# A gated conv/pool macaron decoder step on eight cores: first FFN begun on x*(1+scale), with the shift as a bias

## The diff under test

`setup` now runs only the conditioning blocks 2 and 3, which hold the scale (the host's reordering of columns is dropped), and a scaled operand `hpre` = x*(1+scale) is made, four chunks behind each of them. The first weight block of the FFN is loaded in its two halves (channels 0 to 3, 4 to 7), and its matmuls are issued in the same two halves on `hpre`. Hidden chunks 0 to 3 are computed on `hpre` and copied from PSUM to SBUF (`early_keep`). Blocks 0 and 1, with the shift, are loaded past the ring into `VS` and run before hidden chunk 3. 64 matmuls of 17 columns give the product of the shift with the same weights (`shift_bias`), which `finish_early` adds to the four kept chunks from the hooks of hidden chunks 4 to 7. `h_shifted` makes the full `hA`, used from hidden chunk 4. The rest of the conditioning blocks stand at other places: five in `ffn_in` of group a, four in its `ffn_out`, three in `ffn_in` of group b, two in the second FFN as before. x comes in 8 DMAs on two queues instead of 4 on one.

```diff
@@ -341,9 +341,9 @@
         def P3(ap, g):
             return ap.rearrange("p (t n) -> p t n", n=g.NB)
 
-        def mm(outs, lhs, rhs, nk, order=None, mid=None):
+        def mm(outs, lhs, rhs, nk, order=None, mid=None, i0=0, i1=None):
             order = list(range(nk)) if order is None else list(order)
-            for i, k in enumerate(order):
+            for i, k in list(enumerate(order))[i0:i1]:
                 lt, rt = lhs(k), rhs(k)
                 if mid is not None and i == nk // 2:
                     mid()
@@ -363,11 +363,15 @@
         def wblock(src, n=SLOT, key=()):
             s = rctr[0] % NSLOT
             rctr[0] += 1
+            for h in range(2):
+                whalf(s, src, n, h, key)
+            return s
+
+        def whalf(s, src, n, h, key=()):
             m = (n // 256) * 128
-            for h, (a, z) in enumerate(((0, m), (m, n))):
-                dst = ring[:, s, a:z]
-                dma("pool", "w%d%d" % (s, h), [(dst, src[:, a:z])], list(key), [dst], max_dma_last_dim=8192)
-            return s
+            a, z = ((0, m), (m, n))[h]
+            dst = ring[:, s, a:z]
+            dma("pool", "w%d%d" % (s, h), [(dst, src[:, a:z])], list(key), [dst], max_dma_last_dim=8192)
 
         def sl(s, kn, cw):
             return ring[:, s, 0:kn * cw].rearrange("p (k n) -> p k n", n=cw)
@@ -406,10 +410,16 @@
 
         gate_f = {2: 0.5 / ALPHA, 5: 0.5 / ALPHA, 8: 0.5 / ALPHA}
 
-        def ada_block(i):
-            s = wblock(w_ada[i])
+        def ada_load(i):
+            w = VS[:, i * SLOT:(i + 1) * SLOT]
+            dma("pool", "s_a%d" % i, [(w, w_ada[i])], [], [w], max_dma_last_dim=8192)
+            return w
+
+        def ada_block(i, w=None):
+            if w is None:
+                w = ring[:, wblock(w_ada[i]), :]
             bank = 6 + (i % 2)
-            v = sl(s, KC, 512)
+            v = w.rearrange("p (k n) -> p k n", n=512)
 
             def fn(e):
                 ins = None
@@ -418,9 +428,8 @@
                         ins = e.matmul(ps[:, bank, m * 17:(m + 1) * 17], v[:, k, m * 128:(m + 1) * 128], cT[:, k, :],
                                        start=(k == 0), stop=(k == KC - 1))
                 return ins
-            S.add("pe", fn, reads=[ring[:, s, :], cT[:, :, :]], writes=[ps[:, bank, 0:68]])
-            pieces = [(2 * i, 2, 0), (8 + 2 * i, 2, 34)] if i < 4 else [(4 * i, 4, 0)]
-            for idx, n, o in pieces:
+            S.add("pe", fn, reads=[w, cT[:, :, :]], writes=[ps[:, bank, 0:68]])
+            for idx, n, o in [(4 * i, 4, 0)]:
                 src = ps[:, bank, o:o + n * 17].rearrange("p (m t) -> p m t", t=17)
                 dst = modT[:, idx:idx + n, :]
                 bb = baT[:, idx:idx + n].unsqueeze(2).to_broadcast([128, n, 17])
@@ -449,22 +458,88 @@
         def setup():
             dma("sp", "s_c", [(cin[:, :, :], c_all.rearrange("p (c t) -> p c t", t=17))], [], [cin[:, :, :]])
             dma("sp", "s_p", [(baT[:, :], ba_d[:, :]), (pT[:, :], pv_d[:, :])], [], [baT[:, :], pT[:, :]])
-            for i in range(4):
-                o = VB[:, 2 * i * GA.W:(2 * i + 2) * GA.W].rearrange("p (c n) -> p c n", c=2)
-                dma("sp", "s_x%d" % i, [(o, x_d["a"][2 * i:2 * i + 2].rearrange("c p n -> p c n"))], [], [o])
             mset(ones_bf[:, :], 1.0 / D)
             mset(epsT[:, 0:1], EPS)
             mset(epsT[:, 1:2], EPS_DN)
             mset(h_t["a"][:, :, NP + SW:GA.W], 0.0)
             act(cT[:, :, :], cin[:, :, :], AF.Silu)
+            for i in range(KC):
+                o = chunk(VB, GA, i)
+                dma("sp" if i % 2 == 0 else "act", "s_x%d" % i, [(o, x_d["a"][i])], [], [o])
             for m, f in gate_f.items():
                 b = baT[:, m * 8:(m + 1) * 8]
                 S.add("dve", lambda e, b=b, f=f: e.tensor_scalar_mul(out=b, in0=b, scalar1=f), reads=[b], writes=[b])
-            for i in range(4):
-                ada_block(i)
-                for c in (2 * i, 2 * i + 1):
-                    h_main(GA, c, chunk(VB, GA, c), 0, "dve")
-                    h_samp(GA, c, chunk(VB, GA, c), 0)
+            mset(hpre[:, :, NP + SW:GA.W], 0.0)
+            ada_block(2)
+            sv = [rctr[0] + 1, rctr[0] + 2]
+            whalf(sv[0], ffn_in_w[0][0], SLOT, 0)
+            h_scaled(0, 4)
+            v = sl(sv[0], KC, 512)
+            early_mm(v, 0, 0, 4)
+            ada_block(3)
+            rctr[0] += 1
+            whalf(sv[0], ffn_in_w[0][0], SLOT, 1)
+            h_scaled(4, 8)
+            early_mm(v, 0, 4, 8)
+            early_keep(0)
+            wblock(ffn_in_w[0][1])
+            return [v, sl(sv[0] + 1, KC, 512)]
+
+        def h_scaled(ca, cb):
+            for c in range(ca, cb):
+                o, i_ = hp(c)[:, 0:NP], chunk(VB, GA, c)[:, 0:NP]
+                if c % 2:
+                    act(o, i_, AF.Identity, scale=modp(1, c))
+                else:
+                    S.add("dve", lambda e, o=o, i_=i_, s=modp(1, c): e.tensor_scalar_mul(out=o, in0=i_, scalar1=s),
+                          reads=[i_, modp(1, c)], writes=[o])
+                tt(hp(c)[:, NP:NP + SW], chunk(VB, GA, c)[:, NP:NP + SW], mods(1, c), ALU.mult)
+
+        XV = VB[:, :].rearrange("p (c n) -> p c n", n=GA.W)
+        hpre = R[:, 14616:14616 + 8352].rearrange("p (c n) -> p c n", n=GA.W)
+        shb = cin[:, :, :].rearrange("p c t -> p (c t)").bitcast(BF16)[:, 0:KC * 17].rearrange("p (c t) -> p c t", t=17)
+        pre = [XS[:, i, :] for i in range(3)] + [mean_sb[:, :], rstd_sb[:, :]] + [
+            R[:, 8352 + 2088 * i:8352 + 2088 * i + 2088].bitcast(F32) for i in range(3)]
+
+        def hp(c):
+            return hpre[:, c, :]
+
+        def early_mm(v, j, i0=0, i1=None):
+            for b in range(2):
+                o = b * 256 + (j % 2) * 128
+                mm(bank(b, GA), lambda k, o=o: v[:, k, o:o + 128], hp, KC, None, None, i0, i1)
+
+        def early_keep(j):
+            act(P3(pre[2 * j], GA), pb(0, GA), AF.Copy)
+            cpy(P3(pre[2 * j + 1], GA), pb(1, GA))
+
+        def shift_bias(vs):
+            for j in range(4):
+                for b in range(2):
+                    i = 2 * j + b
+                    o = b * 256 + (j % 2) * 128
+                    out = ps[:, 6, i * 17:(i + 1) * 17]
+                    mm([(out, 0, 17)], lambda k, o=o, j=j: vs[j // 2][:, k, o:o + 128], lambda k: shb[:, k, :], KC)
+            p6 = ps[:, 6, 0:136].rearrange("p (i t) -> p i t", t=17)
+            cpy(csb[:, :, :], p6[:, :, 1:17])
+            cpy(mpv[:, :, 0:1], p6[:, :, 0:1])
+
+        def h_shifted():
+            for c in range(KC):
+                h_main(GA, c, chunk(VB, GA, c), 0, "act" if c in (1, 4, 6) else "dve")
+            t = ctx[:, :, :]
+            tt(t, XV[:, :, NP:NP + SW], modT[:, 8:16, 1:17], ALU.mult)
+            tt(h_t["a"][:, :, NP:NP + SW], t, modT[:, 0:8, 1:17], ALU.add)
+
+        def finish_early(j):
+            a, b = pre[2 * j], pre[2 * j + 1]
+            for i, v in ((2 * j, a), (2 * j + 1, b)):
+                tt(v[:, NP:NP + SW], v[:, NP:NP + SW], csb[:, i, :], ALU.add)
+            z = scr[j % 2]
+            act(z[:, 0:NP], a[:, 0:NP], AF.Silu, bias=mpv[:, 2 * j, 0:1])
+            act(z[:, NP:GA.W], a[:, NP:GA.W], AF.Silu)
+            stt(hid(GA, j)[:, 0:NP], b[:, 0:NP], mpv[:, 2 * j + 1, 0:1], z[:, 0:NP], ALU.add, ALU.mult)
+            tt(hid(GA, j)[:, NP:GA.W], b[:, NP:GA.W], z[:, NP:GA.W], ALU.mult)
 
         def consts_early():
             dma("pool", "s_w", [(mask[:, :, :], mask_d.rearrange("p (c q) -> p c q", q=4)),
@@ -550,9 +625,9 @@
         def shift_state():
             dma("sp", "sshift", [(ncs_d[:, :, :], sconv[:, 1:30, :]), (nps_d[:, :, :], spool[:, 1:15, :])], [], [])
 
-        def ffn_in(g, f, hook):
+        def ffn_in(g, f, hook, b0=0):
             hh = h_t[g.name]
-            for blk in range(FC // 2):
+            for blk in range(b0, FC // 2):
                 s = wblock(ffn_in_w[f][blk])
                 v = sl(s, KC, 512)
                 for jj in range(2):
@@ -1009,30 +1084,41 @@
                         act(V3[:, c, :], V3[:, c, :], AF.Identity, bias=pv("ln3_b", c), scale=pv("ln3_g", c))
                 dma("sp", "yp%d" % i, [(y_d[g.name][4 * i:4 * i + 4, :, c0:c0 + n].rearrange("c p n -> p c n"), v)], [v], [dk("y_b", i)])
 
-        setup()
+        vs = setup()
 
         def hook_f1in_a(j):
-            if j == 1:
+            if j < 8:
+                finish_early(j - 4)
+            if j == 4:
                 consts_early()
-            if j >= 2 and j % 2 == 0 and j <= 12:
-                ada_block(4 + (j - 2) // 2)
-            if j in (15, 19):
-                ada_block(10 + (j - 15) // 4)
+            if j % 3 == 2 and 5 <= j <= 17:
+                ada_block(4 + (j - 5) // 3)
             if j >= 6:
                 build_toep(2 * (j - 6))
                 build_toep(2 * (j - 6) + 1)
             if j == 20:
                 consts_late()
 
-        ffn_in(GA, 0, hook_f1in_a)
```

(26 more changed lines are left out.)

## The computation

```python
def swiglu(h, w_in, w_out):
    gt, up = jnp.split(h @ w_in, 2, axis=-1)
    return (jax.nn.silu(gt) * up) @ w_out

mod = (jax.nn.silu(c) @ w_ada + b_ada)[:, None, :]              # (B, 1, 9D)
sh1, sc1, gt1, sh2, sc2, gt2, sh3, sc3, gt3 = jnp.split(mod, N_MOD, axis=-1)
h = x * (1 + sc1) + sh1
x = layer_norm(DN_ALPHA * x + FFN_RES * gt1 * swiglu(h, ffn1_w_in, ffn1_w_out), ln1_g, ln1_b)
h = x * (1 + sc2) + sh2
...      # convolution branch and pooling branch, merged: m
x = layer_norm(DN_ALPHA * x + gt2 * m, ln2_g, ln2_b)
h = x * (1 + sc3) + sh3
x = layer_norm(DN_ALPHA * x + FFN_RES * gt3 * swiglu(h, ffn2_w_in, ffn2_w_out), ln3_g, ln3_b)
```

## The kernel as it stood

| | before |
|---|---|
| time, median of 3 | 1577.34 us (1568.35 to 1608.14) |
| the profiled execution: its time, and its span | 1569.88 us, 1568.3 us |
| spans of the 8 cores | 1559.1 to 1568.3 us |
| mean granted TensorE clock by core | 0.992 to 0.996 |
| TensorE busy | 1476.0 us (94%) |
| VectorE, ScalarE busy | 690.2 us (44%), 470.8 us (30%) |
| chain that ended last, by engine | PE 83%, DMA 9%, DVE 3%, ACT 2% |

### One profiled run, no edit

One profiled execution on the slowest core, in us unless ns is written; L12 is line 12 of the kernel. 1 busy time (PEld: TensorE's weight loads), 2 busy tenths in 40 slices (PEclk: granted clock), 3 DMA queues, 4 the chain that ended last, 5 costly groups with the idle time before them and its releaser, 6 DMA issues.

```text
span 1568.3 us, 24385 instructions; the slowest of 8 cores (1559.1 to 1568.3 us)
## 1 busy us (share of the span) xinstructions
PE 1476.0 (94%) x9187; PEld 856.5 (55%) x9258; DVE 690.2 (44%) x939; ACT 470.8 (30%) x684; POOL 133.9 (9%) x253
## 2 busy tenths in 40 slices
PE   0799999999999999899998999999999999999995
PEld 0466666544444567666653564445666665444454
DVE  1223333465223366872377587237431134441256
ACT  0011112244112274562136456113431111321124
POOL 2011111000010000000100000000010001000000
PEclk9999999999999999999999999999999999999998
DMA  9999999879858778545577864457699365575522
GB/s 185 176 141 191 190 210 191 173 129 207 154 79 176 136 187 221 153 92 111 80 164 154 222 177 100 102 97 159 125 175 183 68 132 92 118 163 108 104 71 95
DMA packets 94980, 227.03 MB, mean 145 GB/s; under 512 B 10848, under 2 KB 36192, under 8 KB 94688
## 3 DMA queue, kind: packets, MB, share of 16 engines
q0 software_dynamic: 37136, 124.11, 50.3%
q1 hardware_dynamic: 57728, 101.36, 21.0%
HBM read 299.64 MB, written 40.11 MB: 217 GB/s over the span
## 4 chain that ended last, share of the span: by engine, by line
PE 83%; DMA 9%; DVE 3%; issue 2%; ACT 2%; SPq 0%; POOL 0%; DVEq 0%; ACTq 0%; POOLq 0%
PE ps L354 77%; PE ps L769 4%; DMA ring<-ffn_w_in 3%; DMA ring<-w_ada 2%; DMA VS<-R 2%; DVE VB L322 1%; DMA cwv<-tp_dr 1%; PE ps L418 1%; DMA XS<-xr1a 1%; DMA XS<-tp_dr 1%; DVE hA L319 1%; ACT L315 0%; PE ps L544 0%; DVE VB L319 0%; ACT scr L315 0%
## 5 line engine op out<-in xcount | busy, mean ns | idle before, releaser
L354 PE MATMUL ps<-hA,ring 128*128 128x348 bf16 x3072 | 465.1, 311 | 7.4 <-DMA ring<-ffn_w_in 3.4
L354 PE MATMUL ps<-hB,ring 128*128 128x512 bf16 x2000 | 445.2, 380 | 9.0 <-ACT scr L315 2.9
L354 PE MATMUL ps<-R,ring 128*128 128x348 bf16 (+3 forms) x2363 | 397.7, 327 | 1.1 <-DVE VB L322 0.3
L354 PEld LDWEIGHTS ps<-hA,ring 128*128 128x128 bf16 x3072 | 296.8, 97 | 168.1 <-issue 9.8
L354 PEld LDWEIGHTS ps<-hB,ring 128*128 128x128 bf16 x2048 | 200.3, 98 | 247.2 <-issue 11.5
L315 ACT ACTIVATE scr<-ps 128x1044 f32<-128x1044 f32 (+1 forms) x136 | 140.1, 1030 | 624.4 <-PE ps L354 620.3
L319 DVE TENSOR_TENSOR R<-ps,scr 128x1024 bf16<-128x1024 f32 (+2 forms) x112 | 128.8, 1156 | 436.7 <-PE ps L354 391.1
L354 PEld LDWEIGHTS ps<-R,ring 128*128 128x128 bf16 x2378 | 229.2, 97 | 163.5 <-issue 0.9
L315 ACT ACTIVATE scr<-VB 128x1044 f32<-128x1044 f32 (+3 forms) x56 | 51.4, 918 | 289.4 <-DVE VB L322 120.0
L322 DVE SCALAR_TENSOR_TENSOR VB<-ps,modT,XS 128x1024 f32<-128x1024 f32 (+4 forms) x56 | 55.0, 983 | 95.2 <-PE ps L354 90.4
L303 POOL DMA_DIRECT2D ring<-ffn_w_in x88 | 46.6, 531 | 461.0 <-PE ps L354 429.1
(11 more groups left out here) (122 smaller groups left out, 804.9 us busy)
## 6 DMA issues: line engine op xcount, KB each, us to landing
ring<-ffn_w_in POOLq DMA_DIRECT2D x88, 512.0 KB, 10.0
ring<-w_in POOLq DMA_DIRECT2D x40, 512.0 KB, 8.6
ring<-w_ada POOLq DMA_DIRECT2D x36, 512.0 KB, 16.5
ring<-ffn_w_out POOLq DMA_DIRECT2D x48, 352.0 KB, 8.2
XS<-tp_dr SPq DMA_DIRECT2D x48, 288.0 KB, 5.0
tp_dr<-VS SPq DMA_DIRECT2D x32, 288.0 KB, 16.8
XS<-x_b SPq DMA_DIRECT2D x16, 512.0 KB, 10.8
VS<-R SPq DMA_DIRECT2D x128, 64.0 KB, 6.0
```

Source lines behind the costliest of these rows:

```text
L354: ins = e.matmul(o, lt, rt[:, c0:c0 + n], start=(i == 0), stop=(i == nk - 1))
```

## Expected

TensorE was taken to bound nearly everywhere except the start, where it waits for the DMA queues. Chunk 4 starting 10 us sooner, less 1 us, takes 9 from 1569.9 us: 1561 us, range 1549 to 1575.

## Measured

The edit saved 0.58% of the run time.

The changed kernel took 1561.3 us (median of 5 runs) against 1571.5 us (5 runs): the ratio is 0.9942, with a 95% interval of 0.9921 to 0.9963, so 9.1 us less (5.8 to 12.4). That the median came within 0.3 us of the forecast of 1561 us is closer than these runs can tell.

The account below looks back on a forecast made before the run.

Parts of the forecast that it names:

- The sum: Start of the first FFN: landing at about 61 us, then 2, 7.2 and 2 us of TensorE work; chunk 4 at about 72 us.
- six blocks and x: Loads at the start: six conditioning or FFN weight blocks (6.9 us each) and input x (14.3 us), landing at about 61 us.
- 1 us off for the conditioning block: At the start: one conditioning block moved behind the start of chunk 4 takes 1 us from the 10 us gained there.
- the 9 us: Gain at the start of chunk 4, 10 us less 1 us, expected to reach the kernel's end.
- The feared other side: Output half of group a: two more blocks, 14 us of queue, cause weight waits, and x comes later; the time is 1580 us.

## Afterwards

### Why the prediction was right

Main cause: before, TensorE could not begin the first FFN until four conditioning blocks (8 chunks' shift and scale) had come through a full weight queue. With x*(1+scale) as the operand only one of them stands ahead of the first half of the first FFN block, and two ahead of the second: TensorE starts the FFN at 24.0 us instead of 50.2 us, goes on with the second half at 41.3 us instead of about 54 us, and hidden chunks 0 to 2 run while the other two are on their way. Putting only those two loads back ahead of the first FFN block, with all else as changed, took the kernel from 0.9942 of the old time to 1.0047 of it, and moved the start of hidden chunk 4 from 71.6 to 84.6 us (81.9 us before the change).

- The sum said that chunk 4 would start at about 72 us instead of 82.1 us, 10 us sooner. Measured over the eight cores it is 71.6 against 81.9 us: 10.3 us.
- It said that six blocks and x land at about 61 us, and that chunks 0 to 2 are done by then. The last block landed at 59 to 62 us, and chunk 2 ended at 59.7 to 62.6 us. But the sum ran over the last landing, and in the trace no core waits for it: TensorE's own work sets the start of chunk 4. From the second half of the first FFN block (41.3 us) on it does 120 matmuls (20 us), two conditioning blocks (1.6 us), chunk 3 (7.1 us) and the 64 small matmuls (1.6 us) without a pause, which makes 71.6 us. Nothing in the sum worked out TensorE's own time up to chunk 2; that the two paths meet within about 1 us, and the sum came out by the one that does not bind, is luck.
- It left TensorE's clock out. The early burst of 24 matmuls ran in the wait, mostly at half clock; the level then fell again while TensorE was idle, and the 120 matmuls from 41.3 us on paid about 2 us for the climb (20.06 us instead of 18.0 to 18.2). With the first FFN block loaded whole and its 48 matmuls in the plain order the climb falls into the wait, and chunk 4 starts at 71.3 us, against 71.6 us. So the halves earned nothing there.
- It took 1 us off for the conditioning block moved behind chunk 4, and said that the rest of the moved blocks cost the same elsewhere. With the old places put back under the new start the kernel took 0.9944 of the old time, against 0.9942: right. The new places by themselves, with the old start, made it 3.1 us slower (0.9 to 5.3). They take away a 1.8 us wait for a conditioning block and bring a 1.7 us wait for VectorE; at the output half of group b the loss is 0.7 us, and where the rest arises no trace shows.
- It said that the 9 us would reach the end, since the stages behind are bound by TensorE. At the output half of group b, some 450 us into the run, 9.8 us are left, and the whole kernel is 9.1 us faster (5.8 to 12.4).
- The feared other side, waits for weights in the output half of group a where the DMA share was 1.03 already, did not come: with two more blocks there TensorE had no wait in that stage. A DMA share of 1.0 with a ring that holds weights for later blocks is not a shortage; the idle time of TensorE is.

### What to carry to other kernels

When a start waits for a full load queue, ask which bytes the first product truly needs. A term that is additive in the operand can be split off as a small product of its own, here 64 small matmuls for 1.8 us, and its weights can stand behind the first blocks in the queue. Price the gain by the first landing after which TensorE never waits again, not by its first matmul: that one came 26 us earlier here, and the kernel gained 9. Work put into the wait as a short burst can be worth less than its length: here it ran mostly at half clock, the level fell again behind it, and the matmuls that followed lost about 2 us. Read the clock of a start from the spacing of the matmuls, not from the clock column alone.

### What the runs showed of the hardware

TensorE's first long matmuls (348 columns) run at half speed in every one of these kernels, at some 290 ns from start to start, and then at 149 ns: the 1.2 GHz and the 2.4 GHz level. Up to then the engine had done one to four blocks of 32 matmuls of 17 columns (1.0 us each) and had waited otherwise. In the kernel before (core 2), where the first long matmul starts at 50.2 us:

```profile
51.00:53.00 2.00, 2.00 (x8) 1.05 (x7) 0.69 (x3) 0.00 (x0) 0.00 (x0) 1.00 1.03 166
57.00:59.00 2.00, 2.00 (x16) 1.30 (x14) 0.00 (x0) 0.58 (x1) 0.00 (x0) 1.00 1.04 156
```

Eight matmuls fall in the first 2 us and sixteen in the later 2 us, and both windows say 1.00. The trace holds clock records only from the first rise on (at 52.9 to 56.4 us over the cores of this kernel, 26.7 to 30.3 us in the changed one), and a window without a record shows 1.00. So a 1.00 ahead of the first rise is not a measured clock; the spacing of the matmuls is. The Trainium skill, "TensorE: Matmul & The Clock Gate", section "Part 1: The HAM clock gate", calls the half clock the default that activity lifts. These rows agree with it.

In the changed kernel the level rose during the burst of 24, which ended at 28.5 to 31.0 us, fell again at 31.7 to 35.7 us on all eight cores while TensorE waited, and came back at 43.8 to 47.4 us, after the matmuls had begun again at 40.0 to 43.5 us. In the kernel before and in the one without halves there was one rise and no fall at the start. With the shift's loads put first the same burst stood at 44 us, and the level fell behind it on seven of the eight cores, for 3.4 to 6.8 us; there the 120 matmuls took 19.6 to 20.8 us, and 17.98 us on the eighth. No run varied the length of the burst or of the wait alone.

A conditioning block's 32 matmuls of 17 columns hardly feel the clock: 1.01 us at granted 0.50 (37.64 us in the changed kernel), 0.95 us at full clock (74.09 us in the kernel before).
